# Rounding and splitting large weight chunks by halves instead of whole, in a two-block fp32 network on one core

## The chip, the core and the metric

The kernel runs on one core of one Trainium2 chip, in one launch. The metric is the device time of an execution in microseconds (us). Before the change it is 1981.7 us, the median of three runs (1977.56 to 1983.45).

## What is computed

The reference is a network of two blocks in fp32. The first block has two layers on 256 latent and 256 context rows of width 1024: modulation, a combined projection, latent-compressed and neighbourhood attention, a gated merge with an output projection, and a squared-relu feed-forward part of width 4096. Its second layer needs the latent rows only. The second block has two layers that mix four kinds of sequence operators on 256 rows. The change touches the weights of the first block alone, from the gate on:

```python
def gated_merge(gate_logits, y_mla, y_na, w_mla_o, w_na_o, w_out):
    g = jax.nn.sigmoid(gate_logits.astype(jnp.float32)).astype(y_mla.dtype)
    y = g[..., :D_MODEL] * (y_mla @ w_mla_o) + g[..., D_MODEL:] * (y_na @ w_na_o)
    return y @ w_out

def squared_relu_mlp(h, w_ff1, w_ff2):
    return jnp.square(jax.nn.relu(h @ w_ff1)) @ w_ff2
...
    for l in range(DEPTH):
        last = l == DEPTH - 1
...
        x_lat = x_lat + gt1 * gated_merge(gl, y_mla, y_na, w_mla_o[l], w_na_o[l], w_out[l])
        if not last:
...
            x_ctx = x_ctx + cgt2 * squared_relu_mlp(h2_c, w_ff1[l], w_ff2[l])
        h2 = modulate(rms_norm(x_lat, g_mlp[l]), sh2, sc2)
        x_lat = x_lat + gt2 * squared_relu_mlp(h2, w_ff1[l], w_ff2[l])
```

## The kernel before, in words

**Products.** Activations lie with features on the 128 partitions and rows of x along the free axis: 512 columns in layer 0 (context and latent), 256 in layer 1. An fp32 product is made of three matmuls (`split_product`, L578 to L580): high part by high part, low by high, high by low. Each operand is therefore split: the high part is a rounded copy (fp32r), the low part the rest. A tile of a weight matrix here is 128 output features by 1024 inputs, 8 k-steps of 128; one tile makes 24 matmuls.

**Weights.** All weights come by one DMA queue (SP) in chunks, in a fixed order. The large chunks (kind 1: g1, g2, mo, no, out, ff1 and ff2 of the first block) have 2048 elements per partition, 1 MB, which are two tiles: g2 of one feature tile and mo with no of the same, or two consecutive tiles of out, ff1 or ff2. A large chunk lands in one of three ring slots (`RAW = 3`). ScalarE (ACT) writes the high part into one of two pairs `w_parts` (L1428: an ACTIVATE Copy, "S" below); VectorE (DVE) subtracts it from the ring slot and writes the low part beside it (L1957, "D" below). While attention of the next stage runs, the chunks of g1, g2 are split by two 1024-element instructions on each engine (`split_half`, L1442 and L1967), but the signal is given behind the second of them. Small chunks (kind 3, 1024 elements, L1426 and L1954) have buffers of their own.

**Order.** Each engine runs its own list of instructions, in the order of the code. In the slot of tile n, ACT and DVE call `split_weights(key)`, which splits every chunk up to one chunk ahead of the tile's own (`ahead=2`); so a split comes in the slot of a chunk's first tile, for the chunk behind it. S waits until the chunk that had the same pair before (two chunks back) has been used by PE in full, and for its DMA. D waits for S (`w_hi`), PE for D (`w_lo`), once per chunk. SP reloads a ring slot when D has read it.

**Layer 1, ff1.** The feed-forward part has four groups of 8 ff1 tiles and 8 ff2 tiles; an ff2 tile takes the 8 results of its group as its k-steps. After tile n of ff1, DVE does relu from the PSUM bank (L2479), ACT squares it (L1681, "sq") and makes the rounded copy (L1683, "cp"), and DVE the low part of it (L1975, "low", which gives `b_lo`). DVE's list has relu of tile n ahead of low of tile n-1. After an ff2 tile DVE adds to the residual (L2415).

**Layer 1, gate stage.** Per feature tile n PE does g2, mo and no; ACT does an Exp of the g2 logits (L1659) and two logistic functions as a logarithm and an Exp each (L1405, L1407); DVE adds one (L1910), multiplies (L2389) and adds (L2392); ACT makes the rounded copy of the merged tile (L1651, `yg_hi`) and DVE its low part (L2382, `yg_lo`), one tile late. The output projection uses all eight of them, adds to the residual and squares the sum for a norm (L625 on PE), after which L2460, L1475 and L2470 make the input of ff1 (`h_parts`).

The functions that set all this for the three engines:

Of the kernel before, what the change touches and what calls it, by code (L numbers as in the profile page):

```python
# [34 lines left out]
F32 = mybir.dt.float32  # L35
# [6 lines left out]
KT = D // P  # L42
# [221 lines left out]
def program(nc, dram, numbers):  # L264
# [3 lines left out]
    with ctx:  # L268
# [39 lines left out]
        def chunk_used(i):  # L308

            return numbers.get(("chunk_used", i), ("none",))  # L310
# [75 lines left out]
        def split_end(key, ahead):  # L386

            i = place[key][0]
            if slots[i][0] == 1:
                return min(i + ahead, next(j for j in range(i, len(slots)) if slots[j][0] != 1))  # L390
            end = next((j for j in range(i, len(slots)) if slots[j][0] == 1), len(slots))
            return ([j for j in range(i, end) if slots[j][0] == 3][0:ahead] or [i])[-1] + 1
# [154 lines left out]
        def _(pe):  # L547
# [6 lines left out]
            def weights(*key):  # L554

                i, off, nk, w = place[key]
                if i != used["chunk"]:
                    used["chunk"] = i
                    pe.wait_ge(*event(loaded(i), i))
                used["open"].add(i)  # L560
                slot = (small if slots[i][0] > 1 else ring)[:, slots[i][1], :]
                return slot[:, off:off + nk * w].rearrange("p (k w) -> p k w", k=nk)

            def split_weights(key):

                i, off, nk, w = place[key]
                if i != used["chunk"]:
                    used["chunk"] = i
                    pe.wait_ge(*event("w_lo", i))
                used["open"].add(i)  # L570
# [22 lines left out]
            def full(ins, *key, more=False):  # L593

                ins.then_inc(*signal("psum_full", *key))
                for i in used["open"]:
                    seen[("chunk_used", i)] = ("psum_full", *key)
                if not more:
                    used["open"] = set()

            def half_full(ins, *key):

                i = place[key][0]
                ins.then_inc(*signal("half_used", *key))
                seen[("chunk_used", i)] = ("half_used", *key)
                used["open"].discard(i)
# [630 lines left out]
        def _(sp):  # L1237
# [77 lines left out]
        def _(act):  # L1315
# [96 lines left out]
            def split_weights(key, ahead=2):  # L1412

                for i in range(split_next["at"], split_end(key, ahead)):
                    kd, slot, _, pair, before = slots[i]
                    split_next["at"] = i + 1
                    if kd not in (1, 3):
                        continue
                    size = chunks[i][1]
                    act.wait_ge(*event(loaded(i), i))  # L1420
                    for j in before or []:
                        act.wait_ge(*event(*chunk_used(j)))
                    if before is None:
                        act.wait_ge(*event("h_lo", "h", l_now[0], KT - 1))
                    if kd == 3:
                        act.activation(small_hi[:, pair, 0:size], small[:, slot, 0:size], ACT.Copy).then_inc(*signal("w_hi", i))  # L1426
                        continue
                    act.activation(w_parts[pair][:, 0, 0:size], ring[:, slot, 0:size], ACT.Copy).then_inc(*signal("w_hi", i))  # L1428


            def split_half(i, a):

                _, slot, _, pair, before = slots[i]
                cols = slice(SLOT // 2 * a, SLOT // 2 * a + SLOT // 2)
                if a == 0:
                    split_next["at"] = i + 1
                    act.wait_ge(*event(loaded(i), i))
                    for j in before or []:
                        act.wait_ge(*event(*chunk_used(j)))
                    if before is None:  # L1440
                        act.wait_ge(*event("h_lo", "h", l_now[0], KT - 1))
                ins = act.activation(w_parts[pair][:, 0, cols], ring[:, slot, cols], ACT.Copy)  # L1442
                if a:
                    ins.then_inc(*signal("w_hi", i))
# [6 lines left out]
            for l in range(L):  # L1451
# [201 lines left out]
                for n in range(KT):  # L1653
# [17 lines left out]
                else:  # L1671
                    split_weights(("out", l, KT - 1))
# [206 lines left out]
        def _(dve):  # L1879
# [64 lines left out]
            def split_weights(key, ahead=2):  # L1944

                for i in range(split_next["at"], split_end(key, ahead)):
                    kd, slot, _, pair, _ = slots[i]
                    split_next["at"] = i + 1
                    if kd not in (1, 3):
                        continue  # L1950
                    size = chunks[i][1]
                    dve.wait_ge(*event("w_hi", i))
                    if kd == 3:
                        dve.tensor_tensor(small_lo[:, slot, 0:size], small[:, slot, 0:size],  # L1954
                                          small_hi[:, pair, 0:size].bitcast(F32), ALU.subtract).then_inc(*signal("w_lo", i))
                        continue
                    dve.tensor_tensor(w_parts[pair][:, 1, 0:size], ring[:, slot, 0:size],  # L1957
                                      w_parts[pair][:, 0, 0:size].bitcast(F32), ALU.subtract).then_inc(*signal("w_lo", i))

            def split_half(i, a):  # L1960
# [3 lines left out]
                if a == 0:  # L1964
                    split_next["at"] = i + 1
                    dve.wait_ge(*event("w_hi", i))
                ins = dve.tensor_tensor(w_parts[pair][:, 1, cols], ring[:, slot, cols],  # L1967
                                        w_parts[pair][:, 0, cols].bitcast(F32), ALU.subtract)
                if a:
                    ins.then_inc(*signal("w_lo", i))  # L1970
# [90 lines left out]
            for l in range(L):  # L2061
# [332 lines left out]
                for n in range(KT):  # L2394
# [6 lines left out]
                    merge("g1", "mo", n)  # L2401
                    if n:
                        low_yg(n - 1)
# [40 lines left out]
                if l == 0:  # L2444
                    split_weights(("out", l, KT - 1))
# [457 lines left out]
```

## Time and profile before

| what | value |
|---|---|
| median of three runs | 1981.7 us (1977.56, 1983.45, 1981.70) |
| the profiled execution's own time | 1978.23 us |
| its span on the core, granted clock | 1976.3 us, 0.99 |
| PE busy | 1876.7 us (95%) |
| DVE busy | 1358.1 us (69%) |
| ACT busy | 913.2 us (46%) |
| whole splits of large chunks, D (L1957) | 87, 199.3 us busy |
| whole splits of large chunks, S (L1428) | 86, 164.0 us busy |

The page gives the share of the span in which an engine was busy. PE is busy in 95% of it, so what remains is small: the waits of PE, one by one, show where. A granted clock of 1.0 is TensorE's level of 2.4 GHz, 0.5 that of 1.2 GHz. Times on the trace count from the span's start: layer 0 goes on to about 865 us, the gate stage of layer 1 begins at 1101, its feed-forward part at 1182 and the second block at 1377.

### The profile page before, as it was taken

How to read it: one execution, taken by the hardware profiler on the slowest of the kernel's cores; microseconds unless marked ns; L12 is line 12 of the kernel's file. 1: busy time of each engine (PE TensorE's matmuls, PEld its weight loads, DVE VectorE, ACT ScalarE, POOL GpSimd, SP SyncE). 2: the span in 40 equal slices, each digit the busy share in tenths (PEclk: the TensorE clock that was granted, in tenths of full speed). 3: DMA queues.
4: the chain of work that ended last, by engine and by line, in shares of the span. 5: the costliest groups of instructions: out<-in, count | busy, mean ns of one | idle time of the engine just before them, and what ended most of it. 6: DMA issues, size and time to landing. Idle time of an engine off the chain costs nothing.

```text
span 1976.3 us, 29270 instructions
## 1 busy us (share of the span) xinstructions
PE 1876.7 (95%) x11406; PEld 1590.3 (80%) x11406; DVE 1358.1 (69%) x2421; ACT 913.2 (46%) x1603; POOL 27.8 (1%) x56
## 2 busy tenths in 40 slices
PE   7999999999999999999999989999999989999997
PEld 3777556688888888887756889999999879999886
DVE  6666675688788887765577566665767755767764
ACT  3345565543423231354565654444444643544552
POOL 0000000000000000000000000000000000000000
PEclk9999999999999999999999999999999999999998
DMA  7332201255354545323132454444454325554322
GB/s 290 126 107 68 120 27 60 97 163 183 103 220 176 209 182 202 143 85 101 53 145 68 146 189 169 171 173 157 163 162 138 96 97 171 162 160 141 106 86 97
DMA packets 55896, 272.21 MB, mean 138 GB/s; under 512 B 6352, under 2 KB 7504, under 8 KB 38608
## 3 DMA queue, kind: packets, MB, share of 16 engines
q1 hardware_dynamic: 48272, 225.40, 33.1%
q0 software_dynamic: 7488, 44.94, 6.5%
q8 instruction: 92, 1.51, 0.3%
q14 instruction: 44, 0.36, 0.1%
HBM read 269.27 MB, written 1.05 MB: 137 GB/s over the span
## 4 chain that ended last, share of the span: by engine, by line
PE 71%; DVE 13%; ACT 9%; issue 5%; DMA 1%; SPq 0%; ACTq 0%; DVEq 0%
PE bank L578 18%; PE bank L580 17%; PE bank L579 17%; ACT w_parts L1428 3%; PE bank L925 2%; DVE small_lo L1954 2%; PE bank L933 2%; PE bank L730 2%; PE bank L614 2%; DMA wide<-in_ada 1%; PE bank L1206 1%; PE bank L1208 1%; PE bank L1207 1%; PE bank L625 1%; PE bank L1022 1%
## 5 line engine op out<-in xcount | busy, mean ns | idle before, releaser
L578 PE MATMUL bank<-h_hi,small_hi 128*128 128x256 f32 (+3 forms) x992 | 312.1, 315 | 12.3 <-DVE small_lo L1954 6.2
L579 PE MATMUL bank<-h_lo,small_hi 128*128 128x256 f32 (+3 forms) x992 | 301.8, 304 | 0.0
L580 PE MATMUL bank<-h_hi,small_lo 128*128 128x256 f32 (+3 forms) x992 | 301.7, 304 | 0.0
L1954 DVE TENSOR_TENSOR small_lo<-ring,small_hi 128x1024 fp32r<-128x1024 f32 (+1 forms) x192 | 226.4, 1192 | 107.4 <-ACT small_hi L1426 105.9
L579 PE MATMUL bank<-h_parts,w_parts 128*128 128x256 f32 (+1 forms) x784 | 262.8, 335 | 0.0
L1957 DVE TENSOR_TENSOR w_parts<-ring,w_parts 128x2048 fp32r<-128x2048 f32 x87 | 199.3, 2291 | 91.9 <-ACT w_parts L1428 91.9
L1428 ACT ACTIVATE w_parts<-ring 128x2048 fp32r<-128x2048 f32 x86 | 164.0, 1907 | 176.1 <-PE bank L580 176.1
L578 PE MATMUL bank<-b_parts,w_parts 128*128 128x256 f32 (+1 forms) x656 | 218.8, 334 | 1.5 <-DVE w_parts L1957 1.1
L580 PE MATMUL bank<-b_parts,w_parts 128*128 128x256 f32 (+1 forms) x656 | 217.9, 332 | 0.0
L579 PE MATMUL bank<-b_parts,w_parts 128*128 128x256 f32 (+1 forms) x656 | 217.8, 332 | 0.0
L578 PEld LDWEIGHTS bank<-h_hi,small_hi 128*128 128x128 f32 (+2 forms) x992 | 187.8, 189 | 26.9 <-issue 13.9
L579 PEld LDWEIGHTS bank<-h_lo,small_hi 128*128 128x128 f32 (+2 forms) x992 | 187.8, 189 | 10.9 <-issue 2.2
L1426 ACT ACTIVATE small_hi<-ring 128x1024 fp32r<-128x1024 f32 (+1 forms) x192 | 192.8, 1023 | 6.3 <-DMA ring<-in_w 6.1
L580 PEld LDWEIGHTS bank<-h_hi,small_lo 128*128 128x128 f32 (+2 forms) x992 | 187.6, 189 | 8.8
L578 PE MATMUL bank<-h_parts,w_parts 128*128 128x256 f32 (+1 forms) x528 | 178.4, 338 | 9.8 <-DVE w_parts L1957 4.2
L580 PE MATMUL bank<-h_parts,w_parts 128*128 128x256 f32 (+1 forms) x528 | 176.0, 333 | 0.0
L579 PEld LDWEIGHTS bank<-h_parts,w_parts 128*128 128x128 f32 x784 | 150.2, 192 | 13.5
L578 PEld LDWEIGHTS bank<-b_parts,w_parts 128*128 128x128 f32 x656 | 124.5, 190 | 15.1 <-issue 3.1
L580 PEld LDWEIGHTS bank<-b_parts,w_parts 128*128 128x128 f32 x656 | 124.6, 190 | 12.0
L579 PEld LDWEIGHTS bank<-b_parts,w_parts 128*128 128x128 f32 x656 | 124.6, 190 | 11.9
L578 PEld LDWEIGHTS bank<-h_parts,w_parts 128*128 128x128 f32 x528 | 101.2, 192 | 21.9 <-issue 9.3
L2010 DVE SCALAR_TENSOR_TENSOR prob<-lowrank,c_rows 128x1024 f32<-128x1024 f32 x96 | 113.3, 1217 | 0.0
(300 smaller groups left out, 3759.0 us busy)
## 6 DMA issues: line engine op xcount, KB each, us to landing
ring<-in_w SPq DMA_DIRECT2D x204, 512.0 KB, 3.5
ring<-in_w SPq DMA_DIRECT2D x96, 1024.0 KB, 4.8
lowrank<-in_rows POOLq DMA_DIRECT2D x24, 1024.0 KB, 5.1
prob<-in_rows POOLq DMA_DIRECT2D x24, 512.0 KB, 3.8
wide<-in_ada SPq DMA_DIRECT2D x8, 1024.0 KB, 9.9
ring<-in_w SPq DMA_DIRECT2D x14, 384.0 KB, 3.1
lowrank<-in_bias POOLq DMA_DIRECT2D x2, 2048.0 KB, 11.2
x<-in_x SPq DMA_DIRECT2D x2, 1024.0 KB, 9.9
```

The costliest lines, as they stand in the source:

```text
L578: pe.matmul(ps, w[0][:, k, :], hi, start=k == 0, stop=False)
L579: pe.matmul(ps, w[0][:, k, :], lo, start=False, stop=False)
L580: return pe.matmul(ps, w[1][:, k, :], hi, start=False, stop=k == nk - 1)
L614: mm = pe.matmul(out, w[:, k, :], src(k), start=first and k == 0, stop=last and k == nk - 1)
L730: mm = pe.transpose(ps[:, P * k:P * k + P], given("prob", (g, u))[:, P * k:P * k + P], ident)
L925: return pe.matmul(ps[:, 0:P * nk], qs[r, a, q:q + P], ks[r, a, 0:P * nk], start=True, stop=True)
L933: mm = pe.matmul(ps[VD * a:VD * a + VD, 0:T], vs[:, k, v:v + VD], turned[:, a, k, :], start=k == 0, stop=k == nk - 1)
L1426: act.activation(small_hi[:, pair, 0:size], small[:, slot, 0:size], ACT.Copy).then_inc(*signal("w_hi", i))
L1428: act.activation(w_parts[pair][:, 0, 0:size], ring[:, slot, 0:size], ACT.Copy).then_inc(*signal("w_hi", i))
L1954: dve.tensor_tensor(small_lo[:, slot, 0:size], small[:, slot, 0:size], small_hi[:, pair, 0:size].bitcast(F32), ALU.subtract).then_inc(*sig ...
L1957: dve.tensor_tensor(w_parts[pair][:, 1, 0:size], ring[:, slot, 0:size], w_parts[pair][:, 0, 0:size].bitcast(F32), ALU.subtract).then_inc(* ...
L2010: ins = dve.scalar_tensor_tensor((product1 if l else product if b < 40 else product2)[:, s, :], w, 1.0, c_rows[:, s, :], ALU.mult, ALU.mul ...
```

## The change

Every large chunk is now rounded and split by two instructions of 1024 elements, one per tile, everywhere. Each half has its own signals: S of a half waits until PE has used the same half of the chunk two back (`halves_used`), D waits for its S, PE waits for the half that its tile needs, and gives it back by itself. `split_weights(key)` on ACT and DVE no longer splits a whole chunk in the slot of the first tile: its end is counted in halves (`splits_until`), and in the slot of tile n one half is split, that of tile n+3. In the gate stage of layer 1 a call for ("mo", l, n) is added on both engines, so that the second half is split there. In layer 0 the call ahead of the norm takes both halves of the last chunks (`fine=False`). SP waits for the second half's D. The arithmetic, the chunks, their order, the DMAs and the buffers are as they were; ACT has 86 more instructions and DVE 87.

```diff
-        def split_end(key, ahead):
+        def half_of(key):
+
+            return place[key][1] // (SLOT // 2)
+
+        def splits_until(at, key, ahead, fine):
 
             i = place[key][0]
             if slots[i][0] == 1:
-                return min(i + ahead, next(j for j in range(i, len(slots)) if slots[j][0] != 1))
...
+                end = min(2 * (i + ahead) + (half_of(key) if fine else 0),
+                          2 * next(j for j in range(i, len(slots)) if slots[j][0] != 1))
...
+            return [(h // 2, h % 2) for h in range(at, end) if slots[h // 2][0] == 1 or (slots[h // 2][0] == 3 and h % 2 == 0)], end
...
             def split_weights(key):
 
                 i, off, nk, w = place[key]
-                if i != used["chunk"]:
-                    used["chunk"] = i
-                    pe.wait_ge(*event("w_lo", i))
-                used["open"].add(i)
+                piece = (i, half_of(key)) if slots[i][0] == 1 else (i,)
+                if piece != used["chunk"]:
+                    used["chunk"] = piece
+                    pe.wait_ge(*event("w_lo", *piece))
+                used["open"].add(piece)
...
                 for j in old:
                     if slots[j][0] == 1:
-                        sp.wait_ge(*event("w_lo", j))
+                        sp.wait_ge(*event("w_lo", j, 1))
...
-            def split_weights(key, ahead=2):
-
-                for i in range(split_next["at"], split_end(key, ahead)):
...
-                    act.activation(w_parts[pair][:, 0, 0:size], ring[:, slot, 0:size], ACT.Copy).then_inc(*signal("w_hi", i))
...
+            def split_half(i, a):
+
+                _, slot, _, pair, before = slots[i]
+                cols = slice(SLOT // 2 * a, SLOT // 2 * a + SLOT // 2)
+                split_next["at"] = 2 * i + a + 1
+                if a == 0:
+                    act.wait_ge(*event(loaded(i), i))
...
+                for used in halves_used(a, before or []):
+                    act.wait_ge(*event(*used))
+                act.activation(w_parts[pair][:, 0, cols], ring[:, slot, cols], ACT.Copy).then_inc(*signal("w_hi", i, a))
+
+            def split_weights(key, ahead=2, fine=True):
+
+                pieces, end = splits_until(split_next["at"], key, ahead, fine)
+                for i, a in pieces:
+                    if slots[i][0] == 1:
+                        split_half(i, a)
                         continue
...
                     logistic(e[:, 0:cw], "gate_one", "gate_sig", "g2", l, n)
+                    if l:
+                        split_weights(("mo", l, n))
                     if n:
                         split_yg(n - 1)
...
-                    split_weights(("out", l, KT - 1))
+                    split_weights(("out", l, KT - 1), fine=False)
...
+                dve.wait_ge(*event("w_hi", i, a))
+                dve.tensor_tensor(w_parts[pair][:, 1, cols], ring[:, slot, cols],
+                                  w_parts[pair][:, 0, cols].bitcast(F32), ALU.subtract).then_inc(*signal("w_lo", i, a))
...
                     merge("g1", "mo", n)
+                    if l:
+                        split_weights(("mo", l, n))
                     if n:
                         low_yg(n - 1)
```

Where the instructions stand, at two places. First ACT in ff1 of layer 1, before (L1428 is S, L1681 sq, L1683 cp):

```order
L1428 ACTIVATE w_parts_50<-ring 128x2048
L1681 ACTIVATE probT<-probT 128x256
L1683 ACTIVATE b_parts<-probT 128x256
L1681 ACTIVATE probT<-probT 128x256
L1683 ACTIVATE b_parts<-probT 128x256
L1428 ACTIVATE w_parts_49<-ring 128x2048
```

and after the change (L1436 is S of a half, L1691 sq, L1693 cp):

```order
L1436 ACTIVATE w_parts_50<-ring 128x1024
L1691 ACTIVATE probT<-probT 128x256
L1693 ACTIVATE b_parts<-probT 128x256
L1436 ACTIVATE w_parts_49<-ring 128x1024
L1691 ACTIVATE probT<-probT 128x256
L1693 ACTIVATE b_parts<-probT 128x256
L1436 ACTIVATE w_parts_49<-ring 128x1024
```

One S of 2048 for two tiles has become an S of 1024 ahead of each tile's sq and cp. DVE in the same place, before (L1957 is D, L2479 relu, L1975 low):

```order
L1957 TENSOR_TENSOR w_parts_49<-ring,w_parts_49 128x2048
L2479 TENSOR_SCALAR probT<-bank 128x256
L1975 TENSOR_TENSOR b_parts<-probT,b_parts 128x256
L2479 TENSOR_SCALAR probT<-bank 128x256
L1975 TENSOR_TENSOR b_parts<-probT,b_parts 128x256
L1957 TENSOR_TENSOR w_parts_50<-ring,w_parts_50 128x2048
```

and after the change (L1960 is D of a half, L2486 relu, L1980 low):

```order
L1960 TENSOR_TENSOR w_parts_49<-ring,w_parts_49 128x1024
L2486 TENSOR_SCALAR probT<-bank 128x256
L1980 TENSOR_TENSOR b_parts<-probT,b_parts 128x256
L1960 TENSOR_TENSOR w_parts_49<-ring,w_parts_49 128x1024
L2486 TENSOR_SCALAR probT<-bank 128x256
L1980 TENSOR_TENSOR b_parts<-probT,b_parts 128x256
L1960 TENSOR_TENSOR w_parts_50<-ring,w_parts_50 128x1024
```

Each relu now stands behind a D, and each low behind the relu of the next tile as before. The second place is ACT in the gate stage of layer 1, one feature tile, before (L1659 and L1407 Exp, L1405 logarithm, L1651 yg_hi):

```order
L1428 ACTIVATE w_parts_49<-ring 128x2048
L1659 ACTIVATE tmp<-bank 128x256
L1405 ACTIVATE wide<-wide 128x256
L1407 ACTIVATE wide<-wide 128x256
L1405 ACTIVATE tmp<-tmp 128x256
L1407 ACTIVATE tmp<-tmp 128x256
L1651 ACTIVATE yg_hi<-lowrank 128x256
L1428 ACTIVATE w_parts_50<-ring 128x2048
```

and after the change (L1667, L1420, L1418 and L1659 in the same order):

```order
L1436 ACTIVATE w_parts_49<-ring 128x1024
L1667 ACTIVATE tmp<-bank 128x256
L1418 ACTIVATE wide<-wide 128x256
L1420 ACTIVATE wide<-wide 128x256
L1418 ACTIVATE tmp<-tmp 128x256
L1420 ACTIVATE tmp<-tmp 128x256
L1436 ACTIVATE w_parts_50<-ring 128x1024
L1659 ACTIVATE yg_hi<-lowrank 128x256
L1436 ACTIVATE w_parts_50<-ring 128x1024
```

The S of g2's half stands at the head of the tile, as the whole S did; the S of mo's half stands behind the last Exp, ahead of yg_hi.

## Rows read from the trace of the kernel before

**Rows 1.** The page, costliest groups (line engine op, names and shapes, count; busy us, mean ns; idle).

```profile
L1957 DVE TENSOR_TENSOR w_parts<-ring,w_parts 128x2048 fp32r<-128x2048 f32 x87 | 199.3, 2291 | 91.9 <-ACT w_parts L1428 91.9
L1428 ACT ACTIVATE w_parts<-ring 128x2048 fp32r<-128x2048 f32 x86 | 164.0, 1907 | 176.1 <-PE bank L580 176.1
```

**Rows 2.** Waits of PE, whole execution (us in total, times, longest us).

```profile
PE bank L578 <- DVE w_parts L1957: 10.6, 13, 2.8
```

**Rows 3.** Stretches: length, busy of PE, PEld, DVE, ACT, POOL; PEclk, DMA share, GB/s.

```profile
533.00:863.00 330.00, 330.00 (x1490) 274.59 (x1489) 263.17 (x386) 100.03 (x101) 14.81 (x28) 1.00 0.50 180
526.80:530.20 3.40, 3.40 (x9) 2.62 (x9) 3.40 (x6) 1.74 (x4) 0.53 (x1) 0.50 0.74 288
1101.05:1104.00 2.95, 2.95 (x25) 2.95 (x25) 2.95 (x9) 2.33 (x3) 0.00 (x0) 1.00 0.64 197
1182.10:1185.60 3.50, 3.50 (x19) 3.50 (x19) 3.50 (x10) 2.36 (x5) 0.00 (x0) 0.51 0.93 374
```

**Rows 4.** Timeline of ACT, attention of layer 1: start, duration, instruction.

```profile
1054.18 1.04 ACT L1442 ACTIVATE w_parts<-ring 128x1024 fp32r<-128x1024 f32 x1
1055.13 0.37 ACT L1637 ACTIVATE wide<-bank 128x256 f32<-128x256 f32 x1
```

**Rows 5.** Timeline of DVE, the same place.

```profile
1055.26 1.23 DVE L1967 TENSOR_TENSOR w_parts<-ring,w_parts 128x1024 fp32r<-128x1024 f32 x1 [1.26 <-ACT w_parts L1442]
1056.40 0.43 DVE L1923 TENSOR_TENSOR bank<-bank,lowrank 128x256 f32<-128x256 f32 x1
```

**Rows 6.** Waits of PE, attention of layer 1 from 1055 to 1096.

```profile
PE bank L578 <- DVE w_parts L1967: 0.7, 3, 0.2
```

**Rows 7.** Chain of waits at the start of layer 0's feed-forward part.

```profile
523.41 2.30 DVE w_parts L1957
```

**Rows 8.** Chain of waits, gate stage of layer 1: start, duration, what.

```profile
1114.19 1.81 ACT w_parts L1428
...
1120.72 1.82 ACT w_parts L1428
```

**Rows 9.** Waits of PE from 1101 to 1182, layer 1 up to the feed-forward part.

```profile
PE bank L578 <- DVE h_parts L2470: 2.7, 1, 2.7
PE bank L578 <- DVE yg_lo L2382: 1.5, 2, 1.1
PE bank L625 <- DVE sq L1900: 1.0, 1, 1.0
```

**Rows 10.** Groups by shape, feed-forward part of layer 1, 1185 to 1375.

```profile
L2415 DVE SCALAR_TENSOR_TENSOR x<-bank,par,x 128x256 f32<-128x256 f32 x31 | 14.7, 480 | 8.3 <-PE bank L580 8.3
```

**Rows 11.** Timeline of ACT, two tiles of ff1 in layer 1.

```profile
1198.62 1.90 ACT L1428 ACTIVATE w_parts<-ring 128x2048 fp32r<-128x2048 f32 x1
1203.21 0.42 ACT L1681 ACTIVATE probT<-probT 128x256 f32<-128x256 f32 x1 [2.69 <-DVE probT L2479]
1203.66 0.42 ACT L1683 ACTIVATE b_parts<-probT 128x256 fp32r<-128x256 f32 x1
...
1204.42 0.42 ACT L1683 ACTIVATE b_parts<-probT 128x256 fp32r<-128x256 f32 x1
1204.74 1.90 ACT L1428 ACTIVATE w_parts<-ring 128x2048 fp32r<-128x2048 f32 x1
```

**Rows 12.** Timeline of DVE, the same two tiles.

```profile
1200.55 2.29 DVE L1957 TENSOR_TENSOR w_parts<-ring,w_parts 128x2048 fp32r<-128x2048 f32 x1 [2.13 <-ACT w_parts L1428]
1202.76 0.42 DVE L2479 TENSOR_SCALAR probT<-bank 128x256 f32<-128x256 f32 x1
...
1204.12 0.42 DVE L1975 TENSOR_TENSOR b_parts<-probT,b_parts 128x256 fp32r<-128x256 f32 x1 [0.27 <-ACT b_parts L1683]
```

**Rows 13.** Timeline of PE, from ff1 to ff2 in layer 1, first group.

```profile
1208.69 0.28 PE L580 MATMUL bank<-h_parts,w_parts 128*128 128x256 f32 x1
1209.07 0.36 PE L578 MATMUL bank<-b_parts,w_parts 128*128 128x256 f32 x1
```

**Rows 14.** Waits of PE, feed-forward part of layer 1, 1185 to 1375.

```profile
PE bank L578 <- DVE w_parts L1957: 2.7, 6, 1.6
```

More of the change, by code:

```diff
@@ L306, in take, with chunk_used @@
             return rings[ring_name][s]
-        def chunk_used(i):
-            return numbers.get(("chunk_used", i), ("none",))
+        def chunk_used(i, *a):
+            return numbers.get(("chunk_used", i, *a), ("none",))
         def given(ring_name, key):
@@ L384, in program, with halves_used @@
         slots = ring_slots(chunks)
-        def split_end(key, ahead):
+        def half_of(key):
+            return place[key][1] // (SLOT // 2)
+        def splits_until(at, key, ahead, fine):
             i = place[key][0]
             if slots[i][0] == 1:
-                return min(i + ahead, next(j for j in range(i, len(slots)) if slots[j][0] != 1))
-            end = next((j for j in range(i, len(slots)) if slots[j][0] == 1), len(slots))
-            return ([j for j in range(i, end) if slots[j][0] == 3][0:ahead] or [i])[-1] + 1
+                end = min(2 * (i + ahead) + (half_of(key) if fine else 0),
+                          2 * next(j for j in range(i, len(slots)) if slots[j][0] != 1))
+            else:
+                end = next((j for j in range(i, len(slots)) if slots[j][0] == 1), len(slots))
+                end = 2 * ([j for j in range(i, end) if slots[j][0] == 3][0:ahead] or [i])[-1] + 2
+            return [(h // 2, h % 2) for h in range(at, end) if slots[h // 2][0] == 1 or (slots[h // 2][0] == 3 and h % 2 == 0)], end
+        def halves_used(a, before):
+            return [e for j in before for e in
+                    ([chunk_used(j, a)] if slots[j][0] == 1 else [chunk_used(j)] if a == 0 else [])]
         def loaded(i):
@@ L595, in full @@
                 ins.then_inc(*signal("psum_full", *key))
-                for i in used["open"]:
-                    seen[("chunk_used", i)] = ("psum_full", *key)
+                for piece in used["open"]:
+                    seen[("chunk_used", *piece)] = ("psum_full", *key)
                 if not more:
@@ L1410, in _ @@
             l_now = [0]
-            def split_weights(key, ahead=2):
-                for i in range(split_next["at"], split_end(key, ahead)):
[L1415 to L1427, printed above, removed]
-                    act.activation(w_parts[pair][:, 0, 0:size], ring[:, slot, 0:size], ACT.Copy).then_inc(*signal("w_hi", i))
             def split_half(i, a):
@@ L1434, in split_half @@
                 cols = slice(SLOT // 2 * a, SLOT // 2 * a + SLOT // 2)
+                split_next["at"] = 2 * i + a + 1
                 if a == 0:
-                    split_next["at"] = i + 1
                     act.wait_ge(*event(loaded(i), i))
-                    for j in before or []:
-                        act.wait_ge(*event(*chunk_used(j)))
                     if before is None:
                         act.wait_ge(*event("h_lo", "h", l_now[0], KT - 1))
-                ins = act.activation(w_parts[pair][:, 0, cols], ring[:, slot, cols], ACT.Copy)
-                if a:
-                    ins.then_inc(*signal("w_hi", i))
+                for used in halves_used(a, before or []):
[6 more added lines that the diff above has]
+                        split_half(i, a)
+                        continue
+                    _, slot, _, pair, before = slots[i]
+                    size = chunks[i][1]
+                    act.wait_ge(*event(loaded(i), i))
+                    for j in before:
+                        for used in [chunk_used(j)] if slots[j][0] == 3 else [chunk_used(j, 0), chunk_used(j, 1)]:
+                            act.wait_ge(*event(*used))
+                    act.activation(small_hi[:, pair, 0:size], small[:, slot, 0:size], ACT.Copy).then_inc(*signal("w_hi", i))
+                split_next["at"] = max(split_next["at"], end)
             act.preload_act_table_set("natural_log_exp_and_others")
@@ L1942, in _ @@
             split_next = {"at": 0}
[L1944 to L1958, printed above, removed]
             def split_half(i, a):
@@ L1963, in split_half, with split_weights @@
                 cols = slice(SLOT // 2 * a, SLOT // 2 * a + SLOT // 2)
-                if a == 0:
-                    split_next["at"] = i + 1
+                split_next["at"] = 2 * i + a + 1
+                dve.wait_ge(*event("w_hi", i, a))
+                dve.tensor_tensor(w_parts[pair][:, 1, cols], ring[:, slot, cols],
+                                  w_parts[pair][:, 0, cols].bitcast(F32), ALU.subtract).then_inc(*signal("w_lo", i, a))
+            def split_weights(key, ahead=2, fine=True):
+                pieces, end = splits_until(split_next["at"], key, ahead, fine)
+                for i, a in pieces:
+                    if slots[i][0] == 1:
+                        split_half(i, a)
+                        continue
+                    _, slot, _, pair, _ = slots[i]
+                    size = chunks[i][1]
                     dve.wait_ge(*event("w_hi", i))
[L1967 to L1970, printed above, removed]
+                    dve.tensor_tensor(small_lo[:, slot, 0:size], small[:, slot, 0:size],
+                                      small_hi[:, pair, 0:size].bitcast(F32), ALU.subtract).then_inc(*signal("w_lo", i))
+                split_next["at"] = max(split_next["at"], end)
             def low_part(parts, k, src, cols, name, *key):
```

10 lines of the change are left out of this document (5 added, 5 removed).

## Prediction

> **What bounds the kernel now.** I first read the groups by line and the waits of TensorE (PE), to learn whether the work that the change touches is ever waited for; then the timelines and the chain of waits at the places where it is. In the groups, one 2048-element split costs 1.9 us on ScalarE (ACT, called S below) and 2.3 us on VectorE (DVE, called D) [rows 1]. In PE's waits, PE stood 10.6 us in 13 places for a D of this kind, at most 2.8 us [rows 2]. This is all that a finer split can give back directly: about half a per cent of the span. PE is the bound nearly everywhere else. In the large middle part of layer 0 (512 columns) PE is busy for the whole 330 us [rows 3]; there S, D, relu and square have 5.3 us per tile, and halves can neither gain nor cost. The places that count are all where a tile has 256 columns: 24 matmuls, 0.12 us apart (25 of them in 2.95 us [rows 3]), so **2.88 us per tile, 5.76 per chunk**.
>
> The price of a half is in the trace already, because attention splits its chunks by halves: an S of 1024 takes 1.04 us, and ACT starts its next instruction 0.95 us after its start [rows 4]; a D of 1024 takes 1.23 us, and DVE's next starts 1.14 us after [rows 5]. With the hand-over of 0.03 us or so, S to D is 1.08 us.
>
> **The change, part by part** (negative is a gain).
>
> *Attention of layer 1.* The halves exist, but their signals come only behind the second. PE waits three times for it, 0.7 us in all [rows 6]. With a signal per half, the first is there long before. Between 0 and twice the wait (restart and a softmax piece that sits behind the late D): I take **-1.3**.
>
> *Start of the feed-forward part of layer 0.* PE waits for a whole D that ends last in the chain [rows 7]; now it needs 1.04 + 1.23 in place of 1.9 + 2.3: **-1.9**. Behind this wait PE ran 9 matmuls of 512 columns in 3.4 us at a granted clock of 0.50 (the 1.2 GHz level), where 0.222 us each would be 2.0 [rows 3]. With a wait of 0.9 us I expect no such stretch: **-1.4**, or 0 if it stays.
>
> *Gate stage of layer 1.* Its first chunk waits for a whole D that holds DVE 2.2 us (PE's longest wait, 2.8 [rows 2]), now for 1.14: **-1.1**. Then S and D of the next chunk stand at the head of a cycle that lasts 6.53 us, from S to S [rows 8], where PE needs 5.76: 0.77 lost, five times. After the change only one half of S and D (1.08 + 1.14 in place of 4.04) stands ahead of the gate's arithmetic, and the S of the second half (0.95) is put behind it by the added call at "mo": 6.53 - 4.04 + 2.22 + 0.95 = 5.66, under 5.76. So **-3.9**. The price: that call also puts an S and a D ahead of the last yg_hi and yg_lo, for which PE already waits 1.5 us at the start of the output projection [rows 9]: 0.95 + 1.14 = **+2.1** (0 if DVE comes early).
>
> *Output projection of layer 1.* Per tile, S 1.08, D 1.14, residual 0.48 [rows 10], hand-over 0.03 and a square that holds ACT for some 0.32 (as the same shape's cp does in rows 11) follow one another: 3.05 against PE's 2.88. Eight tiles fall behind by 1.4, which shows at the norm, where PE waits for sq already [rows 9]: **+1.4**.
>
> *Feed-forward of layer 1, ff1.* Here I expect the loss. ACT's order was S, sq, cp, sq, cp per chunk of two tiles and is now S, sq, cp per tile; DVE's D, relu, low likewise. On DVE relu stands behind D, which waits for S; on ACT the next S stands behind sq and cp, which wait for relu. Before, the cycle was S to relu 4.14 (D and relu are DVE's), relu to sq 0.45, sq to cp 0.45, the second sq and cp 0.76, cp to S 0.32: 6.12 by the rows [rows 11, 12], 0.36 over PE's 5.76, and PE waited a little at each chunk (0.38 - 0.12 = 0.26 at one of them [rows 13]). Now it is 1.08 + 1.14 + 0.45 + 0.45 + 0.32 = **3.44 per tile against PE's 2.88**. The weights themselves stay in time, since they are split three tiles ahead; what falls behind is relu and low, so the wait moves to the first tile of ff2, which needs all eight of b_lo. In a group that starts at 0: PE ends the first tile at 3.08 (2.76 + 0.28 + hand-over), so relu 0 starts there and relu 7 at 3.08 + 7 x 3.44 = 27.2; sq 27.6, cp 28.1, and low, 0.46 behind cp [rows 12], ends at 28.95. PE gets to the eighth k-step of ff2 at 23.04 + 7 x 0.36 = 25.6: a wait of 3.5, mostly one step earlier. Before it lost 4 x 0.36 = 1.4 per group. Three groups: 3 x 2.1 = +6.3. In the first group the first two tiles run together, so the chain starts one tile later: a wait of 6.3, against 1.4 and the 1.6 of its one long wait [rows 14]: +3.3. Together **+9.6**.
>
> *Elsewhere.* The very last chunk: -0.4. The 87 additional waits of PE stand on semaphores that are set already, SP's wait on the second half is the event it had, and DMA is as before: 0. The doubled instructions cost 2 x 1.14 - 2.21 = 0.07 us on DVE [rows 5, 12] and 2 x 0.95 - 1.81 = 0.09 on ACT [rows 4, 8], 87 and 86 times [rows 1], some 6 and 8 us spread over stages; where they bind they are in the cycles above, elsewhere PE's full 330 us [rows 3] hide them.
>
> A rule speaks against the change here: the Trainium skill, "VectorE: DVE Perf Modes", on the TRN2 errata, says that operations on SBUF pay a fixed latency per instruction and advises large tiles. If that cost lay on the path everywhere, the time would be some 6 us longer by DVE alone; the trace agrees on the size, but shows it hidden in layer 0.
>
> *New stretches at the lower clock.* A wait of 2.7 us before the feed-forward part of layer 1 (for h_parts [rows 9]) was followed by 19 matmuls in 3.5 us at 0.51, where 0.12 each would be 2.3; the 2.8 us at the gate stage were not (clock 1.00 [rows 3]). The four new waits before ff2 are of that length or longer. Bounds are 0 and 4 x 1.2 = 4.8; rows stand on both sides, so I take half, **+2.4**.
>
> *Sum:* -1.3 - 1.9 - 1.4 - 1.1 - 3.9 + 2.1 + 1.4 + 9.6 - 0.4 + 2.4 = **+5.5** us. The profiled execution took 1978.2, 3.5 below the median of 1981.7 (runs from 1977.6 to 1983.5), so 1983.7 against it and **1987.2** as a median: +0.28%. No difference under 0.3% (6 us) can be told from none here.
>
> **The rivals.**
>
> *Faster: the lead covers the chain.* If relu does not wait for D (because halves at this place are shorter than in attention, or PE comes later than I think), ff1's losses go: not +9.6 but -7.2 (3 x 1.4 + 3.0), no new clock stretch, and the sum is -13.7: 1968. It turns on one number: ACT's cycle from S to S in ff1 must be under 2.88 us, not 3.44. For it: weights are three tiles ahead, and ACT is busy 46% only. Against it: all five steps have rows, and four of them are in one queue order. The Trainium skill, "Perfetto Trace Analysis", on optimizing Scalar and DVE operations, gives the rule for this rival: if these engines are not saturated and cause bubbles elsewhere, breaking up instructions may complete work sooner. By it alone the 10.6 us of waits would go, 1971; the rows agree at the gate stage and contradict it at ff1. A partial case (FF loses a third of what I say, no clock stretch) gives 5.5 - 2.4 - 6.4 = -3.3: 1978. Chance of over 0.3% faster: 0.14.
>
> *Slower: every border drops the clock.* The same sum with 4.8, and with 1.5 to 2 us per stretch or the output projection's waits long enough to lengthen the stretch that stands there: 1990 to 1994. It decides at the first matmuls of ff2, tile 1, in each group: clock 0.5 or 1.0. Chance of over 0.3% slower: 0.38.
>
> *No effect.* The halves don't reach PE, because something else is late at each place by the same time, or gains and losses meet: 1981 to 1984. Together with the forecast itself, that is the case within 0.3%: 0.48.
>
> **The range.** 1977 (gains hold, FF loses a third) to 1994 (all stretches, each at its longer price) leaves out the full gain at 1968 and some worse.
>
> **What would show it.** Right: PE's waits for w_parts shrink from 10.6 to a few us, and a wait for b_parts (low) of about 3 us stands at the start of each ff2 of layer 1, 6 in the first; S follows S by 3.44 us in ff1; the gate stage's cycle is 5.8; the granted clock after 526 is 1.00. Wrong: no wait for b_parts of over 1 us before ff2, or S to S under 2.9 us; a gate stage whose cycle stays over 6; or a stretch of layer 0 in which PE is no longer full.

## The result and the profile after

The changed kernel takes 1991.0 us (median of four runs, 1988.8 to 1991.5) against 1982.3 for the kernel before (1977.6 to 1983.5): a ratio of 1.0043, 95% interval 1.0025 to 1.0061. It is slower by 8.8 us, where +5.5 was forecast and a range of 1977 to 1994 given. The profiled execution after took 1990.9, its span is 1989.0; against the profiled execution before, which was among the fastest of its kind, that is 12.7 us. Some 2.6 us of this difference lie at places that the change does not touch (1.1 at the first weights' arrival, 1.5 near 895 us), so it is read stage by stage below, not as a whole; without them the two traces stand 10 us apart, near the 8.8 of the medians.

The page's groups for the two kinds of split, which answer to [rows 1]:

```profile
L1960 DVE TENSOR_TENSOR w_parts<-ring,w_parts 128x1024 fp32r<-128x1024 f32 x192 | 234.0, 1223 | 85.4 <-ACT w_parts L1436 85.1
L1436 ACT ACTIVATE w_parts<-ring 128x1024 fp32r<-128x1024 f32 x192 | 201.1, 1050 | 170.0 <-PE bank L593 170.0
```

A half costs 1.22 us on DVE and 1.05 on ACT, as the halves of attention did. PE's waits in the whole execution (us in total, times, longest), which answer to [rows 2] and [rows 9] (the wait for h_parts is 2.7 us as before):

```profile
PE bank L591 <- DVE b_parts L1980: 13.9, 7, 2.8
PE bank L638 <- DVE sq L1910: 7.4, 4, 3.2
...
PE bank L591 <- DVE yg_lo L2387: 2.7, 2, 1.6
...
PE bank L591 <- DVE w_parts L1960: 0.8, 1, 0.8
```

PE no longer waits for weights: 10.6 us in 13 places have become 0.8 in one. In their place stand 13.9 us of waiting for the low part of ff1's results (b_parts, L1980), of which there was nothing before. The chain of waits in ff1 of layer 1 shows why; from S to the S of the tile after next (start, duration, what):

```profile
1185.80 1.05 ACT w_parts L1436
...
1188.02 0.43 DVE probT L2486
...
1188.47 0.43 ACT probT L1691
1188.92 0.42 ACT b_parts L1693
...
1192.69 1.05 ACT w_parts L1436
```

S, D, relu, square, copy and S again follow one another: 6.89 us for two tiles. ACT's timeline in the second group has every S 3.44 behind the last, and DVE's has D and relu between S and square:

```profile
1239.89 1.04 ACT L1436 ACTIVATE w_parts<-ring 128x1024 fp32r<-128x1024 f32 x1
1242.56 0.42 ACT L1691 ACTIVATE probT<-probT 128x256 f32<-128x256 f32 x1 [1.62 <-DVE probT L2486]
1243.01 0.42 ACT L1693 ACTIVATE b_parts<-probT 128x256 fp32r<-128x256 f32 x1
1243.33 1.04 ACT L1436 ACTIVATE w_parts<-ring 128x1024 fp32r<-128x1024 f32 x1
```

```profile
1240.96 1.23 DVE L1960 TENSOR_TENSOR w_parts<-ring,w_parts 128x1024 fp32r<-128x1024 f32 x1 [1.88 <-ACT w_parts L1436]
1242.11 0.42 DVE L2486 TENSOR_SCALAR probT<-bank 128x256 f32<-128x256 f32 x1
```

PE needs 2.88 us for a tile, so relu, square and low fall behind by 0.56 a tile and PE meets the lag at the first tile of ff2. In PE's timeline, at that border of the second group:

```profile
1263.56 0.58 PE L591 MATMUL bank<-b_parts,w_parts 128*128 128x256 f32 x1 [2.82 <-DVE b_parts L1980]
1263.94 0.41 PE L592 MATMUL bank<-b_parts,w_parts 128*128 128x256 f32 x1
1264.15 0.41 PE L593 MATMUL bank<-b_parts,w_parts 128*128 128x256 f32 x1
1264.58 0.58 PE L591 MATMUL bank<-b_parts,w_parts 128*128 128x256 f32 x1
```

A wait of 2.82 us, three matmuls, a second short wait (0.43 between two starts), and then every matmul 0.21 us behind the last in place of 0.12: half clock, the level of 1.2 GHz. The stretches behind the four borders, and the one behind the start of layer 0's feed-forward part, in the columns of [rows 3]:

```profile
526.00:530.00 4.00, 4.00 (x20) 3.27 (x19) 3.97 (x7) 2.22 (x3) 0.53 (x1) 1.00 0.67 246
...
1206.00:1216.00 10.00, 7.13 (x34) 6.64 (x35) 5.16 (x7) 4.91 (x9) 0.00 (x0) 0.66 0.60 202
1263.40:1271.00 7.60, 7.42 (x36) 7.13 (x37) 4.13 (x8) 3.15 (x5) 0.00 (x0) 0.57 0.45 146
1315.40:1322.00 6.60, 5.97 (x35) 5.76 (x36) 3.94 (x7) 3.04 (x5) 0.00 (x0) 0.74 0.43 144
1366.60:1373.00 6.40, 5.79 (x33) 5.58 (x34) 3.47 (x6) 2.84 (x5) 0.00 (x0) 0.73 0.37 113
```

At 526 the clock is 1.00 now, where it was 0.50. At all four borders it falls. What a stretch costs: its length less 0.12 us per matmul and less the waits that lie in it (from start to start, less 0.12), so 10.0 - 4.1 - 3.3 = 2.6, 7.6 - 4.3 - 0.5 = 2.8, 6.6 - 4.2 - 0.8 = 1.6 and 6.4 - 4.0 - 0.8 = 1.6, some **9 us** in all. The slow first steps behind each wait (0.22 or 0.38 to the next matmul) are in it.

Matmul by matmul, the two traces stand so (after less before): -3.5 us across the start of layer 0's feed-forward part, -1.9 in attention of layer 1, -0.6 at the first chunk of the gate stage and some -4 over the rest of it, +3 in the output projection and at its norm, -1.8 at the third tile of ff1, where the long wait of [rows 14] is gone. There the changed kernel is 6.2 us ahead; behind the last border it is 13.6 late, and the last chunk gives 0.6 back. From the third tile on, the feed-forward part of layer 1 has cost **20 us**.

### The profile page after: what moved, and what is told of

Same layout as the page of the kernel before. It is cut to its first block, busy times and chain, and to the rows that moved or that the text cites. A ratio compares the mean times of both kernels' runs of the same rounds, so it can differ in the third digit from the quotient of the medians.

```text
span 1989.0 us, 29539 instructions
## 1 busy us (share of the span) xinstructions
PE 1881.8 (95%) x11406; PEld 1599.1 (80%) x11406; DVE 1366.6 (69%) x2508; ACT 925.6 (47%) x1689; POOL 27.8 (1%) x56
## 3 DMA queue, kind: packets, MB, share of 16 engines
HBM read 269.27 MB, written 1.05 MB: 136 GB/s over the span
## 4 chain that ended last, share of the span: by engine, by line
PE 75%; DVE 12%; ACT 7%; issue 4%; DMA 2%; SPq 0%; ACTq 0%; DVEq 0%
PE bank L591 19%; PE bank L593 18%; PE bank L592 18%; PE bank L938 3%; DVE small_lo L1973 2%; PE bank L946 2%; PE bank L743 2%; ACT w_parts L1436 2%; PE bank L627 2%; DMA wide<-in_ada 1%; PE bank L1219 1%; PE bank L1221 1%; PE bank L1220 1%; DVE w_parts L1960 1%; PE bank L1035 1%
## 5 line engine op out<-in xcount | busy, mean ns | idle before, releaser
L1960 DVE TENSOR_TENSOR w_parts<-ring,w_parts 128x1024 fp32r<-128x1024 f32 x192 | 234.0, 1223 | 85.4 <-ACT w_parts L1436 85.1
L1436 ACT ACTIVATE w_parts<-ring 128x1024 fp32r<-128x1024 f32 x192 | 201.1, 1050 | 170.0 <-PE bank L593 170.0
L591 PE MATMUL bank<-b_parts,w_parts 128*128 128x256 f32 (+1 forms) x656 | 223.3, 340 | 13.9 <-DVE b_parts L1980 13.9
L593 PE MATMUL bank<-b_parts,w_parts 128*128 128x256 f32 (+1 forms) x656 | 221.5, 338 | 0.0
L592 PE MATMUL bank<-b_parts,w_parts 128*128 128x256 f32 (+1 forms) x656 | 221.4, 338 | 0.0
L591 PEld LDWEIGHTS bank<-h_hi,small_hi 128*128 128x128 f32 (+2 forms) x992 | 188.5, 190 | 27.2 <-issue 13.9
L591 PEld LDWEIGHTS bank<-b_parts,w_parts 128*128 128x128 f32 x656 | 128.5, 196 | 28.1 <-DVE b_parts L1980 15.9
L592 PEld LDWEIGHTS bank<-b_parts,w_parts 128*128 128x128 f32 x656 | 128.7, 196 | 11.8
L593 PEld LDWEIGHTS bank<-b_parts,w_parts 128*128 128x128 f32 x656 | 128.3, 196 | 11.9
```

Of the source, the lines that this page charges most:

```text
L591: pe.matmul(ps, w[0][:, k, :], hi, start=k == 0, stop=False)
L592: pe.matmul(ps, w[0][:, k, :], lo, start=False, stop=False)
L593: return pe.matmul(ps, w[1][:, k, :], hi, start=False, stop=k == nk - 1)
```

## The experiments

Two sets of four kernels were run. The kernel before had a median of 1982.1 us beside the first set and of 1981.7 beside both.

**Both halves at the chunk's first tile, in the feed-forward part of layer 1.** The edit, on ACT and on DVE:

```diff
-                        split_weights(("ff1", l, n))
+                        split_weights(("ff1", l, n), fine=l == 0)
...
-                        split_weights(("ff2", l, g, n))
+                        split_weights(("ff2", l, g, n), fine=l == 0)
```

> The changed kernel, but in ff1 and ff2 of layer 1 both halves of the next chunk are split in the slot of a chunk's first tile again (by halves, with a signal each). Theory (one S and one D ahead of each relu make a 3.44 us cycle per tile): the cycle becomes S 0.95, S to D 1.08 beside it, two D of 1.14, relu, sq, cp twice, about 5.34 us per two tiles, under PE's 5.76; the waits for b_lo before ff2 and the four stretches at half clock go (20 us of the difference between the two traces lie there, and the small waits of before, 5 us, go too): about 1967 us, granted clock at the four borders 1.0. Rival one (the doubled number of instructions and waits costs by itself): the same number of them remains, so 1988 to 1991. Rival two (the time is lost ahead of the feed-forward part or in layer 0): 1985 or more.

Measured: 1966.2 us, ratio to before 0.992 (0.9907 to 0.9934). The windows and the one wait of PE that is left in this stretch:

```profile
1180.00:1370.00 190.00, 189.00 (x1552) 188.12 (x1551) 121.76 (x192) 96.58 (x149) 0.00 (x0) 1.00 0.49 173
```

```profile
PE bank L638 <- DVE sq L1910: 1.0, 1, 1.0
```

PE is busy for 189.0 of 190.0 us at a clock of 1.00, with as many instructions as the change has. The 1.0 us is the norm that stood there before. So neither the number of splits nor PE's additional waits cost anything that shows, and the loss was in the order of this part alone: the trace is 24.8 us shorter than the change's, of which 20 are what that had lost here and 5 what ff1's cycle, some 0.36 a chunk over PE's, cost the kernel before (of its waits [rows 14] lists only 1.1 us, beside the long one of 1.6). In ACT's timeline the two splits stand together and the cycle is PE's own 5.76; below it, DVE's two D of the first pair:

```profile
1234.02 1.99 ACT L1436 ACTIVATE w_parts<-ring 128x1024 fp32r<-128x1024 f32 x2
1237.82 0.42 ACT L1691 ACTIVATE probT<-probT 128x256 f32<-128x256 f32 x1 [1.81 <-DVE probT L2486]
...
1239.78 1.99 ACT L1436 ACTIVATE w_parts<-ring 128x1024 fp32r<-128x1024 f32 x2
```

```profile
1235.09 2.36 DVE L1960 TENSOR_TENSOR w_parts<-ring,w_parts 128x1024 fp32r<-128x1024 f32 x2 [1.55 <-ACT w_parts L1436]
```

From S to the first square is 3.80 us, where the whole split took 4.59 [rows 11]: D of the first half starts 1.07 behind S and runs beside S of the second half. That is what halves are good for here.

**Relu ahead of D, halves per tile kept.** The edit, on DVE alone, in ff1 of layer 1:

```diff
                         if n < GT * g + GT:
-                            split_weights(("ff1", l, n))
+                            if l == 0:
+                                split_weights(("ff1", l, n))
                             r = take(dve, "raw", ("ff", l, n), ("b_lo", "ff", l, g, n % GT))[:, t0:TT]
...
                             low_part(b_parts, v, given("raw", ("ff", l, n - 1))[:, t0:TT], slice(t0, TT), "b", "ff", l, g)
+                        if l and n < GT * g + GT:
+                            split_weights(("ff1", l, n))
```

> The changed kernel, but on DVE in ff1 of layer 1 the D of a half stands behind relu and low of its slot instead of ahead of relu; ACT's order and all sizes as in the change. Theory: the cycle S, D, relu, sq, cp then spans two tiles, 1.72 us per tile against PE's 2.88, so the waits before ff2 go as they do with whole chunks: about 1967 us. Rival (halves as such, or ACT's order, are what costs): 1988 to 1991, waits for b_lo before ff2 of 3 us as in the change.

Measured: 1966.0 us, ratio 0.9917 (0.9904 to 0.9929). The windows show the same full stretch as in the first experiment:

```profile
1180.00:1370.00 190.00, 189.00 (x1548) 187.80 (x1547) 123.00 (x190) 96.64 (x148) 0.00 (x0) 1.00 0.49 173
```

and DVE's timeline what ends its waiting:

```profile
1235.29 0.42 DVE L2487 TENSOR_SCALAR probT<-bank 128x256 f32<-128x256 f32 x1 [0.99 <-PE bank L593]
1235.63 0.42 DVE L1980 TENSOR_TENSOR b_parts<-probT,b_parts 128x256 fp32r<-128x256 f32 x1
1235.96 1.22 DVE L1960 TENSOR_TENSOR w_parts<-ring,w_parts 128x1024 fp32r<-128x1024 f32 x1
1238.17 0.42 DVE L2487 TENSOR_SCALAR probT<-bank 128x256 f32<-128x256 f32 x1 [0.99 <-PE bank L593]
```

Relu follows relu by 2.88 us and waits for PE, not for a split. Sizes, signals and ACT's list are those of the change; one move on one engine gives back 25 us. The fault is the place of D ahead of relu in a loop that closes within one tile, not the halves.

**Without the added calls for mo.** The edit takes out `split_weights(("mo", l, n))` on both engines.

> The changed kernel without the added calls for mo in the gate stage of layer 1: both halves are split at the head of a feature tile. Theory: the gate stage's cycle is 6.53 - 0.68 = 5.85 us in place of 5.78, PE waits 0.1 us per tile there; the wait for yg_lo at the start of the output projection is 1 to 2 us shorter; in all 1 to 2 us less than the change, 1989.5. Rival (the added call is what makes the gate stage faster): the cycle is back at 6.5 and the time 2 us above the change.

Measured: 1990.0 us, ratio 1.0039 (1.0026 to 1.0051), so about 1 us less than the change, inside the noise. The chain of waits in the gate stage, from S to S:

```profile
1115.43 0.96 ACT w_parts L1436
...
1121.18 0.96 ACT w_parts L1436
```

5.75 us: the added calls do nothing for the gate stage, which has its cycle from the halves alone. PE's waits up to the feed-forward part:

```profile
PE bank L638 <- DVE sq L1908: 4.3, 1, 4.3
...
PE bank L591 <- DVE yg_lo L2385: 1.0, 1, 1.0
```

The wait for yg_lo fell from 2.7 to 1.0, as expected; but 1.1 us of it came back at the norm (3.2 to 4.3) and another 0.9 in the norm's matmuls, which ran at a granted clock of 0.50 (0.69 in the change), so that at the start of ff1 nothing was gained; the 0.8 us between the two traces lie ahead of the gate stage. That the output projection's own cycle holds the norm back fits this; the next kernel takes that cycle away.

**The output projection in the same way.** The first experiment's kernel, without the mo calls, and with `split_weights(("out", l, n), fine=l == 0)`.

> As the first of these (ff1 and ff2 of layer 1 by chunks of two halves), with the output projection of layer 1 in the same way and without the added calls for mo. Theory: the output projection's cycle S, D, residual, square of 3.05 us per tile is gone, so the wait before the norm falls from 3.3 to about 1.2 us, and that for yg_lo by 1 us: 3 us under the first of these, about 1964. Rival (these waits only move to h_parts): the same as the first.

Measured: **1961.9 us**, ratio 0.990 (0.9887 to 0.9914). In the same stretch:

```profile
PE bank L591 <- ACT wide L1645: 2.2, 1, 2.2
PE bank L638 <- DVE sq L1908: 1.0, 1, 1.0
PE bank L591 <- DVE yg_lo L2385: 1.0, 1, 1.0
```

The norm waits 1.0 us, as before the change. 4.3 us under the first experiment, against 3 expected. Between the two traces yg_lo's wait gives 1.7 and the norm's 1.1, and 1.6 is a stretch at the lower clock behind yg_lo that the first experiment's trace has and the change's, with the same waits, has not (see the last section); steps at other places, up to 1.5 us either way, about cancel.

**Waits of different lengths.** In the second group D goes behind relu and low in the last tile, in the third in the last two:

```diff
+                            late = l == 1 and n % GT >= (GT, GT - 1, GT - 2, GT)[g]
+                            if not late:
+                                split_weights(("ff1", l, n))
...
+                        if n < GT * g + GT and late:
+                            split_weights(("ff1", l, n))
```

> The changed kernel, but in ff1 of layer 1 the last tile of the second group and the last two of the third have D behind relu and low instead of ahead of relu; the first and the fourth group are as in the change. It varies the length of the wait before ff2, to see which of it is followed by the lower clock. By the same reckoning as in the prediction the second group's wait is 0.4 + 1.3 us and the third's 0.1. Theory (the stretch at half clock is the consequence of a wait of about 3 us, and a wait of half that has none, as the 1.7 us of the kernel before at 1191 had none): PEclk is 0.5 behind the first and the fourth group and 1.0 behind the second and third; the time is 4 and 5 us less than the change, 1982. Rival (every wait before ff2 is followed by it): PEclk 0.5 behind the second group too, 1984.

Measured: 1982.6 us, ratio 1.0004 (0.9995 to 1.0014). PE's timeline at the second group's border, and the stretches behind the four:

```profile
1259.75 0.39 PE L591 MATMUL bank<-b_parts,w_parts 128*128 128x256 f32 x1 [0.41 <-DVE b_parts L1980]
...
1261.83 0.58 PE L591 MATMUL bank<-b_parts,w_parts 128*128 128x256 f32 x1 [1.46 <-DVE b_parts L1980]
```

```profile
1208.20:1212.00 3.80, 3.78 (x16) 3.49 (x17) 2.69 (x4) 3.03 (x5) 0.00 (x0) 0.50 0.14 17
1262.00:1265.80 3.80, 3.80 (x21) 3.80 (x22) 3.09 (x4) 1.06 (x1) 0.00 (x0) 0.58 0.51 134
1310.00:1313.80 3.80, 3.80 (x32) 3.80 (x33) 3.30 (x5) 1.35 (x2) 0.00 (x0) 1.00 0.88 319
1359.70:1363.00 3.30, 3.30 (x19) 3.30 (x20) 2.75 (x3) 1.46 (x2) 0.00 (x0) 0.66 0.20 29
```

The waits came out as reckoned (0.41 and 1.46 us, three matmuls between them). But the clock fell behind them too, 0.58 over the first 3.8 us, so the theory's half about the clock is wrong: a broken wait of 1.9 us was enough in this execution, where one of 2.8 at the gate stage of the kernel before was not [rows 3]. Only the third group, with one short wait of 0.36, kept 1.00. The time is what the theory gave, 1982; the 1984 of its rival lies within the runs as well (1981.1 to 1985.9), so the time does not decide between them.

**The same order in layer 0.** The fourth kernel with `fine=False` for out, ff1 and ff2 in both layers.

> The fourth kernel of the first set (layer 1 with both halves split at a chunk's first tile, no added calls), and the same order in layer 0's output projection and feed-forward part too; signals and waits by halves remain. Theory (in layer 0 PE's 5.3 us per tile cover either order): the same time as that one, 1961 to 1963. Rival (finer order helps where there is room): 1965 or more.

Measured: 1960.9 us, ratio 0.9897 (0.9882 to 0.9911): the same as the fourth. In layer 0 the order of the halves is free, as PE's 330 full us of 330 [rows 3] said.

**Relu first, with the output projection's order of the fourth kernel.**

> As the fourth kernel of the first set, but with the feed-forward part of layer 1 split half by half per tile and D behind relu and low on DVE. Theory (either cure of the cycle is complete, since both leave no wait in the feed-forward part): the same, 1961 to 1963. Rival (one split per tile is lighter on PE's neighbours than two at once): 1959 or less.

Measured: 1965.6 us, ratio 0.9918 (0.9903 to 0.9933), 3.7 above the fourth kernel and above what either side expected. PE's waits between 1094 and 1190 have one that the fourth has not:

```profile
PE bank L591 <- DVE w_parts L1958: 1.5, 1, 1.5
```

It stands at the third tile of ff1, whose half is split behind relu of the first; with the output projection's coarser order it has not been split earlier. That explains 1.6 us. The other 2 are steps at places that the two kernels have in common (near 892 and 992 us); I leave them open.

**PE waits for whole chunks.** The fourth kernel, and on PE:

```diff
-                    pe.wait_ge(*event("w_lo", *piece))
+                    pe.wait_ge(*event("w_lo", *((i, 1) if slots[i][0] == 1 else (i,))))
```

> The fourth kernel of the first set, but PE waits for the second half of a chunk also where it needs only the first; splits, order and giving back as there. Theory (the finer wait of PE is worth what the starts of the stages show): the start of layer 0's feed-forward part and of the gate stage wait 1.1 us longer each, attention of layer 1 about 1 us in all, perhaps one more stretch at half clock of 1.5 us: 1965 to 1967. Rival (all of the gain is in the order on ACT and DVE): the same, 1961 to 1963.

Measured: 1963.3 us, ratio 0.9906 (0.9891 to 0.992), 1.4 above the fourth kernel, with the two ranges of runs overlapping (1960.8 to 1963.9 and 1962.0 to 1964.7). The waits at the two starts did lengthen, at the feed-forward part of layer 0

```profile
PE bank L591 <- DVE w_parts L1958: 1.9, 1, 1.9
```

where the fourth has 0.7, and at the gate stage:

```profile
PE bank L591 <- DVE w_parts L1958: 2.9, 1, 2.9
```

but the latter is 0.7 more than the fourth's 2.2 there and was given back at the output projection, whose wait for yg_lo fell from 1.0 to 0.3; and attention showed no wait. So PE's finer wait is worth about 1 us; the other 18 us that this kernel is ahead of the kernel before come with the split by halves on ACT and DVE and its order there, not with PE's finer wait. What PE's giving back by halves is worth alone was not tried.

## Why the prediction came out as it did

The direction, the place and the mechanism were right; the size was too small, because one term was taken at half of the range that the rows gave and that range was too narrow.

*ff1 of layer 1.* The cycle of 3.44 us per tile came out to the hundredth (S at 1239.89 and 1243.33), because all its steps had rows in the kernel before. The wait before ff2 was reckoned as 3.5 us, "mostly one step earlier": it is 2.7 to 2.8 in one step and a short one in the next (the reckoning's own numbers, 28.95 less 25.6, give 3.4). In the first group 6.3 was reckoned and 2.0 + 2.8 waited for, plus restarts. Taken as a whole the term of +9.6 holds: 20 us less the 1.8 gained at the third tile and less 9 for the clock leave 9.

*New stretches at the lower clock.* This is the term that failed: +2.4, with bounds 0 and 4.8, measured about 9. Two steps of it were wrong. "Rows stand on both sides, so I take half": the clock fell at all four borders, and in the experiment with shorter waits even behind 1.9 us in two pieces. And the price of one was read from the shorter row, 1.2 us for 19 matmuls. That row itself, matmul by matmul, has 16 intervals of 0.21 us and costs 1.5, since some of the 19 only reach into its window; here it was 1.6 to 2.8, as the stretch lasts for 16 to 24 intervals and the broken wait adds slow restarts. The rival "every border drops the clock" is what happened, with its reckoned 1990 to 1994 against 1991.0. That the median missed the forecast by only 3.8, where this term alone missed by 6.6, is in part luck: the sum was worked out on the trace before, and between the two traces the difference is 12.7.

*Start of layer 0's feed-forward part.* -1.9 and -1.4 forecast, -3.5 measured in the two traces, with the clock at 1.00: right.

*Attention of layer 1.* -1.3 forecast, -1.9 measured; beside the 0.7 for weights, PE's waits for a piece of the softmax (prob) there fell from 2.0 to 1.4.

*Gate stage.* The cycle: 5.66 forecast, 5.78 measured in the chain of waits, against PE's 5.76, so the waits went, worth about 4 us, as forecast:

```profile
1110.08 1.05 ACT w_parts L1436
...
1115.86 1.05 ACT w_parts L1436
```

The first chunk gave -0.6 and not -1.1, because ACT's copy at the end of attention (wide, L1645) became what PE waits for, 2.2 us. The added mo calls, on which the forecast's sum rests, were not needed for it: without them it is 5.75, and they only delay yg_lo.

*Output projection.* yg_lo's wait rose by 1.2 (1.5 to 2.7) and not 2.1, the norm's by 2.2 (1.0 to 3.2) and not 1.4; 3.4 together against 3.5.

*The faster rival* ("the lead covers the chain", 1968) named the right decision point: with ACT's cycle at PE's pace the kernel takes 1966, as two experiments show. The rule of the Trainium skill that was named beside it ("Perfetto Trace Analysis", on optimizing Scalar and DVE operations) holds for the gate stage and fails in ff1 by the order of the queue, not by the size of the pieces. The Trainium skill's rule that spoke against the change ("VectorE: DVE Perf Modes", on the TRN2 errata) is seen in the traces, 1.22 for a half against 2.29 for a whole, so 0.15 us more of D for a chunk. But it asks for tiles of at least 512 elements, which halves of 1024 are, so it spoke against the change less than the prediction has it; the first experiment pays all of the 0.15 and is 0.8% faster than the kernel before.

## What to carry to other kernels

When a split is made finer, ask in which loop between two engines it stands, and how many tiles the loop spans: a split ahead of relu on one engine and behind the square on the other closes a loop of 3.44 us within each tile, while the same split behind relu, or two splits at every second tile, stays under PE's 2.88 us. Halves pay where one engine's first half can run beside the other's second; the finer wait of the consumer alone gave about 1 us here. A new wait on PE can have a second price behind it, the stretch at half clock (1.6 to 2.8 us here); count it matmul by matmul where a trace has one, and let the range hold it for every place where it may occur.

## What the runs showed of the hardware that was not expected

The granted clock falls behind waits of PE that are no longer than others behind which it did not fall. In the kernel before it stayed at 1.00 behind 2.8 us at the gate stage [rows 3] and behind 1.6 us in ff1 [rows 14], as its windows there show:

```profile
1190.70:1193.70 3.00, 2.95 (x25) 2.98 (x25) 0.99 (x3) 2.67 (x5) 0.00 (x0) 1.00 0.65 232
```

In the kernel with waits of different lengths it went to 0.58 over 3.8 us behind 0.41 and 1.46 us with three matmuls between them.

It also differs between executions at a place where the instructions are the same. At the start of the output projection PE waits 1.6 and 1.1 us for yg_lo in the change and in the first experiment alike; behind these waits the change's trace (first line) kept 1.00, and the first experiment's did not:

```profile
1147.20:1154.00 6.80, 5.50 (x44) 5.30 (x44) 4.33 (x8) 2.73 (x4) 0.00 (x0) 1.00 0.30 92
```

```profile
1146.70:1153.50 6.80, 5.53 (x31) 5.32 (x32) 4.17 (x7) 2.73 (x4) 0.00 (x0) 0.75 0.30 100
```

At the four borders of the change it fell each time, and each time again in the kernel without the mo calls, whose waits there are the same. The length of the wait alone does not decide it; what does was not tried, and one trace with a shorter wait cannot tell how often that is followed by it.
